# Doubling inverses of a gated delta rule: the first four levels stored in 32 columns per head, the second product's weights placed by ScalarE in zeroed tiles

## Chip, cores and metric

One Trainium2 chip, eight cores, one program on all of them. The time is device microseconds of the slowest core; the kernel before has a median of 679.02 us over three runs. All data are fp32.

## What is computed

The reference is one layer of a hybrid block: a gated delta rule (GDN) in both directions, an attention with low-rank keys and a differential attention over 1024 latent and 256 context tokens, joined by an output projection. The part that matters here is the triangular inverse inside each chunk of the delta rule:

```python
dec = jnp.where(incl, jnp.exp(jnp.where(incl, diff, 0.0)), 0.0)
kb = kc * bc[..., None]
a_mat = jnp.where(strict, jnp.einsum('nbhik,nbhjk->nbhij', kb, kc) * dec, 0.0)
eye = jnp.eye(GDN_CHUNK, dtype=a_mat.dtype)
t_mat = lax.linalg.triangular_solve(eye + a_mat, jnp.broadcast_to(eye, a_mat.shape),
                                    left_side=True, lower=True)
eg = jnp.exp(gam)[..., None]
u = t_mat @ (vc * bc[..., None])
w = t_mat @ (kb * eg)
```

The kernel uses chunks of 128 tokens, so each core needs inverses of 128 x 128 triangular matrices for four heads, for ten chunks and for the directions that each of them takes part in.

## The kernel before

Each core owns 128 query tokens. It projects its tokens (lines 670 to 760), convolves and normalizes keys, queries and values (to about 360 us), forms the inverses, and then runs the recurrence interleaved with both attentions and the output projection (after 533 us). Every engine has its own hand-written program; semaphores tie them together, and the order of the code is the order on the engine. Nothing is scheduled by a tool. All SBUF lies in one tensor, `arena`, cut into views by hand; `ps` is the PSUM with eight banks.

The inverses are made in seven jobs (`JOBS`), in two groups: group 0 has jobs 0 to 3, group 1 jobs 4 to 6. A job holds a lower and an upper triangular matrix (two chunks, or both directions of one chunk) in one 128 x 128 matrix per head, and works on four heads at once, 128 x 512 elements. `Q` and `P` are the inverse built so far and its transpose, `At` the matrix to invert. One level doubles the size of the inverted diagonal blocks, from 2 to 128 in six levels (0 to 5). A level of one job:

- GpSimd (POOL) writes `M`, a masked `P` (L2118), and for even jobs `N`, a masked `Q` (L2123); for odd jobs VectorE writes `N` (L1834).
- TensorE: `by_at`, `At` as weights times `M`, four products, one per head (L918).
- VectorE masks the result into `X` (L1839, `mask_x`).
- TensorE: `by_n`, `N` as weights times `X` (L930), and `X` as weights times `N` (L937), four products each.
- VectorE subtracts the first from `P` (L1848) and the second from `Q` (L1851), `update`.

In a level all jobs' `by_at` stand ahead of all jobs' `by_n` on TensorE. Level 0 is woven into a run-up: row values by TensorE (L819), exponents by VectorE (L1705), exponentials and weights by ScalarE (L1355, L1360) and POOL (L2100, L2105), key products by TensorE (L905), the weighing into `At` by VectorE (`prepare`, L1810 to L1819, with the first `Q`), a transpose on TensorE (L911, `turn_q`) and a copy of it to `P` by ScalarE (L1367). Group 1's run-up also holds the output of group 0's late jobs (VectorE L1791, L1794; POOL L2087). An fp32 product appears in the trace as two records of LDWEIGHTS and MATMUL, here called passes; a transpose as one.

Of the kernel before, what the change touches and what calls it, by code (L numbers as in the profile page):

```python
# [21 lines left out]
P = 128  # L22
# [54 lines left out]
MASKS = ["neg_f", "neg_b"] + [f"sib{b}" for b in LEVELS] + [f"alt{b}" for b in LEVELS[1:]]  # L77
# [7 lines left out]
def hybrid_block(nc, x, halo_in, ctx_in, cols_d, const_d, masks_d, rope_d, ada_w, ada_g, gate_rows, w_in, w_uq, w_uk, w_uv, w_out,  # L85
                 out):
    es = ExitStack()
    with es:
# [39 lines left out]
        def per_head(ap):  # L128
            return ap.unsqueeze(2).broadcast_to([P, H, P])

# [144 lines left out]
        iv = [[inv_buf(b) for b in (0, 10, 20, 30)], [inv_buf(b) for b in (0, 10, 41)]]  # L275
# [5 lines left out]
        LAST_UPD = 2 * 6 * len(JOBS)  # L281

        def n_mask(g, lev, s):

            by_dve = s % 2 == 1
            count = sum(1 for gg, group in enumerate(INVERSES) for ll in range(6) for ss in range(len(group))
                        if (gg, ll, ss) <= (g, lev, s) and (ss % 2 == 1) == by_dve)
            return sm["n_dve" if by_dve else "n_pool"], count
# [18 lines left out]
        def need_state(eng, m):  # L307
# [89 lines left out]
            at_done qk_done q_step tr_mm p_done m_done n_pool n_dve x_mm xs_done pq_mm upd u_mul  # L397
# [304 lines left out]
        def _(pe):  # L702
# [186 lines left out]
            for g, group in enumerate(INVERSES):  # L889
# [18 lines left out]
                def turn_q(s, q):  # L908
                    pe.wait_ge(sm["q_step"], 2 * (q + 1))
                    for h in range(H):  # L910
                        last = tr(ps[:, 2 * s, h * P:(h + 1) * P], q_of(q)[:, h * P:(h + 1) * P], ident)  # L911
                    last.then_inc(sm["tr_mm"], 1)

                def by_at(lev, s):
                    n = inv_index(g, lev, s)
                    pe.wait_ge(sm["m_done"], n + 1)
                    for h in range(H):
                        last = mm(ps[:, 2 * s, h * P:(h + 1) * P], iv[g][s]["At"][:, h, :], iv[g][s]["M"][:, h, :],  # L918
                                  start=True, stop=True)
                    last.then_inc(sm["x_mm"], 1)  # L920

                def by_n(lev, s):
# [3 lines left out]
                    pe.wait_ge(*n_mask(g, lev, s))  # L926
                    both_ways = lev < 5 or JOBS[q][0] == "pair"
# [5 lines left out]
                    if lev == 0 and JOBS[q][1] == OWN:  # L933
# [8 lines left out]
                for s, q in enumerate(group):  # L942
                    turn_q(s, q)
                    if s >= 1:
                        by_at(0, s - 1)
                    if s >= 2:
                        by_n(0, s - 2)
                by_at(0, last_s - 1)
                by_n(0, last_s - 2)
                by_n(0, last_s - 1)  # L950
                for lev in range(1, 6):
                    for s in range(len(group)):
                        by_at(lev, s)
                    for s in range(len(group)):
# [1328 lines left out]
```

## Time and profile before

| | |
|---|---|
| median of 3 runs | 679.02 us (678.92 to 679.51) |
| profiled execution, its own time | 681.14 us |
| span of its slowest core (6), first to last instruction | 679.3 us |
| spans of the eight cores | 675.5 to 679.3 us |
| mean granted TensorE clock, eight cores | 0.969 to 0.975 |
| PE, DVE, ACT, POOL busy | 90%, 55%, 26%, 27% of the span |
| inverses, group 0 and group 1 | about 373 to 455 us, 455 to 533 us |

PE is TensorE's matmuls, PEld its weight loads, DVE VectorE, ACT ScalarE. L918 is line 918 of the kernel. A granted clock of 1.00 is 2.4 GHz, 0.50 is 1.2 GHz. In a timeline, the brackets at a row's end give how long the engine was idle before and who released it. In a table of stretches, "(x96)" counts instructions.

### The profile page before, as it was taken

To read this page: it belongs to the slowest core of one execution; us is meant where nothing else is said; L and a number is where in the kernel's file an instruction comes from. 1 tells how busy PE (TensorE), PEld (TensorE's weight loads), DVE (VectorE), ACT (ScalarE), POOL (GpSimd) and SP (SyncE) were. 2 spreads that over 40 slices of the span, in tenths; PEclk is the share of its full clock that TensorE was granted. 3 is DMA by queue.
4 is the path that set the end of the run, shared out by engine and by line. 5 is a ranking of instruction groups with operands and counts; after the bars stand their busy time and mean duration, and the time that the engine had idled before them with its cause. 6 is when DMAs were issued, how large, how long until landed. Compare 5 with 4: busy or idle time off the path is not lost. (4 is left out here: it accounts for less than half of the span.)

```text
span 679.3 us, 8313 instructions; the slowest of 8 cores (675.5 to 679.3 us)
## 1 busy us (share of the span) xinstructions
PE 613.0 (90%) x3384; PEld 439.5 (65%) x3384; DVE 372.6 (55%) x624; ACT 174.9 (26%) x315; POOL 180.8 (27%) x156
## 2 busy tenths in 40 slices
PE   2989999999899999999998699994699889978885
PEld 2955555555655665555567699994699666856672
DVE  2711100101416535875467998989688775467762
ACT  5512200310301344424526300012000223333320
POOL 0000004110000121220101767545778562212200
PEclk9979999999999999999999799997699999989999
DMA  8997622201562110210110000000000002243000
GB/s 260 327 331 228 209 70 62 63 30 33 137 231 62 63 45 19 62 32 31 32 56 22 1 1 1 1 1 1 0 1 2 0 1 94 88 160 94 1 1 31
DMA packets 10599, 48.96 MB, mean 72 GB/s; under 512 B 1184, under 2 KB 1568, under 8 KB 8640
## 3 DMA queue, kind: packets, MB, share of 16 engines
q1 hardware_dynamic: 10560, 48.42, 22.6%
q8 instruction: 27, 0.44, 0.3%
q14 instruction: 12, 0.10, 0.0%
HBM read 45.27 MB, written 3.15 MB: 71 GB/s over the span
## 5 line engine op out<-in xcount | busy, mean ns | idle before, releaser
L692 PE MATMUL ps<-arena 128*128 128x512 f32 (+4 forms) x768 | 236.8, 465 | 0.0
L692 PEld LDWEIGHTS ps<-arena 128*128 128x128 f32 x768 | 130.5, 190 | 97.8 <-issue 90.2
L2118 POOL TENSOR_TENSOR arena<-arena 128x512 f32<-128x512 f32 x42 | 56.7, 1360 | 30.0 <-DVE arena L1848 22.1
L1724 DVE SCALAR_TENSOR_TENSOR arena<-arena,cols 128x1312 f32<-128x1312 f32 (+1 forms) x48 | 57.0, 1188 | 1.7
L918 PE MATMUL ps<-arena 128*128 128x128 f32 x336 | 44.8, 289 | 9.0 <-POOL arena L2118 9.0
L918 PEld LDWEIGHTS ps<-arena 128*128 128x128 f32 x336 | 42.0, 203 | 10.6 <-POOL arena L2118 10.6
L2046 POOL TENSOR_TENSOR arena<-arena 128x1024 f32<-128x1024 f32 (+1 forms) x4 | 5.6, 1402 | 158.0 <-PE ps L782 158.0
L937 PE MATMUL ps<-arena 128*128 128x128 f32 x336 | 45.0, 279 | 0.0
L930 PE MATMUL ps<-arena 128*128 128x128 f32 x312 | 43.1, 282 | 0.0
L937 PEld LDWEIGHTS ps<-arena 128*128 128x128 f32 x336 | 41.6, 195 | 0.2 <-DVE arena L1839 0.2
L1574 DVE TENSOR_TENSOR arena<-ps,arena 128x512 f32<-128x512 f32 (+1 forms) x6 | 3.3, 558 | 68.6 <-PE ps L782 37.6
L683 PE MATMUL ps<-arena 128*128 128x512 f32 (+1 forms) x96 | 39.1, 561 | 1.8 <-DVE arena L1504 1.8
L930 PEld LDWEIGHTS ps<-arena 128*128 128x128 f32 x312 | 39.2, 197 | 0.8 <-DVE arena L1839 0.7
L670 PE MATMUL ps<-arena 128*128 128x128 f32 (+1 forms) x176 | 24.2, 294 | 12.6 <-DVE arena L1466 12.4
L2123 POOL TENSOR_TENSOR arena<-arena 128x512 f32<-128x512 f32 x24 | 33.7, 1404 | 0.0
L1851 DVE TENSOR_TENSOR arena<-arena,ps 128x512 f32<-128x512 f32 x42 | 28.7, 685 | 6.6 <-PE ps L937 6.6
L670 PEld LDWEIGHTS ps<-arena 128*128 128x128 f32 (+1 forms) x176 | 22.6, 204 | 14.2 <-issue 12.7
L683 PEld LDWEIGHTS ps<-arena 128*128 128x128 f32 x96 | 18.8, 202 | 19.5 <-issue 18.3
L2156 POOL TENSOR_TENSOR arena<-arena,gates 128x512 f32<-128x512 f32 x11 | 15.1, 1377 | 56.9 <-DVE arena L1888 55.0
L1848 DVE TENSOR_TENSOR arena<-arena,ps 128x512 f32<-128x512 f32 x39 | 26.7, 686 | 5.1 <-PE ps L930 4.6
L1839 DVE TENSOR_TENSOR arena<-ps,arena 128x512 f32<-128x512 f32 x42 | 26.5, 678 | 5.4 <-PE ps L918 5.4
L1247 ACT ACTIVATE arena<-ps 128x1024 f32<-128x1024 f32 x6 | 6.1, 1023 | 80.4 <-PE ps L692 53.8
(268 smaller groups left out, 871.9 us busy)
## 6 DMA issues: line engine op xcount, KB each, us to landing
arena<-in_w_in SPq DMA_DIRECT2D x30, 512.0 KB, 3.7
arena<-in_ada_w SPq DMA_DIRECT2D x8, 1024.0 KB, 26.5
arena<-in_x SPq DMA_DIRECT2D x9, 512.0 KB, 10.4
arena<-in_ada_g SPq DMA_DIRECT2D x2, 2048.0 KB, 10.7
arena<-in_w_out SPq DMA_DIRECT2D x8, 512.0 KB, 6.6
dk_spill<-arena SPq DMA_DIRECT2D x1, 1280.0 KB, 10.8
dv_spill<-arena SPq DMA_DIRECT2D x1, 1280.0 KB, 15.1
arena<-dk_spill SPq DMA_DIRECT2D x1, 1280.0 KB, 5.4
```

Source lines behind the costliest of these rows:

```text
L670: last = nc.tensor.matmul(ps[:, 4 + q % 4, at:at + r], xin[0:r, t, k * P:(k + 1) * P], rs_diag[0:r, t, 0:r], start=True, stop=True)
L683: last = nc.tensor.matmul(ps[:, 3 * i + bank, at:at + w], w_ring[:, i, k * P:(k + 1) * P], hT[:, k, s:s + w], start=(k == 0), stop=(k == K ...
L692: last = nc.tensor.matmul(ps[:, 3 * parity + bank, at:at + w], w_ring[:, i % W_RING, k * P:(k + 1) * P], hT[:, k, s:s + w], start=(k == 0) ...
L918: last = mm(ps[:, 2 * s, h * P:(h + 1) * P], iv[g][s]["At"][:, h, :], iv[g][s]["M"][:, h, :], start=True, stop=True)
L930: last = mm(ps[:, 2 * s, h * P:(h + 1) * P], iv[g][s]["N"][:, h, :], iv[g][s]["X"][:, h, :], start=True, stop=True)
L937: last = mm(ps[:, 2 * s + 1, h * P:(h + 1) * P], iv[g][s]["X"][:, h, :], iv[g][s]["N"][:, h, :], start=True, stop=True)
L1724: op = V.scalar_tensor_tensor(out=dst[:, 0:n], in0=src[:, j:j + n], scalar=wj, in1=dst[:, 0:n], op0=ALU.mult, op1=ALU.add)
L1839: V.tensor_tensor(iv[g][s]["X"], h3(ps[:, 2 * s, :]), heads(cst(f"sib{LEVELS[lev + 1]}")), ALU.mult).then_inc(sm["xs_done"], 1)
L1848: V.tensor_tensor(iv[g][s]["P"], iv[g][s]["P"], h3(ps[:, 2 * s, :]), ALU.subtract).then_inc(sm["upd"], 1)
L1851: V.tensor_tensor(q_of(q), q_of(q), ps[:, 2 * s + 1, :], ALU.subtract).then_inc(sm["upd"], 1 if both_ways else 2)
L2118: G.tensor_tensor(b["M"], b["P"], mask, ALU.mult).then_inc(sm["m_done"], 1)
L2123: G.tensor_tensor(b["N"], h3(q_of(q)), mask, ALU.mult).then_inc(sm["n_pool"], 1)
```

## The change

Levels 0 to 3 (`DENSE = 4` is the first that stays as it was) make blocks of at most 32 x 32 on the diagonal, so `P`, `Q`, `M`, `X` are stored in 32 columns per head there (128 x 128 elements in all, `p_c`, `q_c`, `m_c`, `x_c`). The weights stay 128 x 128: `tmp` is `At` with all but its 32 x 32 diagonal blocks masked off (POOL), and `N` is a tile that POOL fills with zeros once and into whose diagonal blocks ScalarE copies the masked `Q` at each level, one copy per block of 32 partitions (`place_n`). Only the product `N` times `X` is made; `Q` is VectorE's 32 x 32 transpose of the updated `P`, and so is the first `P` from the first `Q` (TensorE's transpose L911 goes away). At level 4 the 32 columns are spread to full tiles: `Q` by VectorE, `M` and `N` by POOL, and the new `P` by ScalarE (a copy with the sign turned, then the four old diagonal blocks). From level 4 on the odd jobs' `N` is by VectorE only in level 5. The masks are stored in the new form too.

```diff
@@ TensorE
                 def by_at(lev, s):
+                        if lev < DENSE:
+                            last = mm(ps[:, 2 * s, h * BLK:(h + 1) * BLK], iv[g][s]["tmp"][:, h, :],
+                                      m_c(q)[:, h * BLK:(h + 1) * BLK], start=True, stop=True)
...
@@ by_n
+                    if lev < DENSE:
+                        for h in range(H):
+                            last = mm(ps[:, 2 * s, h * BLK:(h + 1) * BLK], iv[g][s]["N"][:, h, :],
+                                      x_c(q)[:, h * BLK:(h + 1) * BLK], start=True, stop=True)
+                        last.then_inc(sm["pq_mm"], 2)
+                        return
...
-                    turn_q(s, q)
@@ ScalarE
+                def place_n(lev, s):
+                    q = group[s]
+                    act.wait_ge(sm["n_small"], small_index(g, lev, s) + 1)
+                    for b in range(P // BLK):
+                        rows = slice(b * BLK, (b + 1) * BLK)
+                        op = A(iv[g][s]["N"][rows, :, rows], h32(n_c(q))[rows], ACT.Copy)
+                    op.then_inc(sm["n_act"], 1)
+
                 for s, q in enumerate(group):
-                    act.wait_ge(sm["tr_mm"], q + 1)
...
-                    A(iv[g][s]["P"], ps[:, 2 * s, :], ACT.Copy).then_inc(sm["p_done"], 1)
+                    act.wait_ge(sm["at_done"], total(n_at, q + 1))
+                    for b in range(P // BLK):
+                        rows = slice(b * BLK, (b + 1) * BLK)
+                        op = A(h32(x_c(q))[rows], iv[g][s]["At"][rows, :, rows], ACT.Copy)
+                    op.then_inc(sm["at_c"], 1)
+                    if s >= 2:
+                        place_n(0, s - 2)
+                place_n(0, len(group) - 2)
+                place_n(0, len(group) - 1)
+                for lev in range(1, DENSE):
+                    for s in range(len(group)):
+                        place_n(lev, s)
+                for s, q in enumerate(group):
+                    n = inv_index(g, DENSE, s)
+                    act.wait_ge(sm["pq_mm"], 2 * n + 1)
+                    A(iv[g][s]["P"], h3(ps[:, 2 * s, :]), ACT.Copy, scale=-1.0).then_inc(sm["p_upd"], 1)
+                    act.wait_ge(sm["p_upd"], p_updates(g, DENSE, s) - 1)
+                    for b in range(P // BLK):
+                        rows = slice(b * BLK, (b + 1) * BLK)
+                        op = A(iv[g][s]["P"][rows, :, rows], h32(p_c(s))[rows], ACT.Copy)
+                    op.then_inc(sm["p_upd"], 1)
@@ VectorE
-                    V.tensor_tensor(Qc, b["At"], heads(cst("sib1")), ALU.mult).then_inc(sm["q_step"], 1)
...
-                    V.tensor_tensor(Qc, heads(ident), Qc, ALU.subtract).then_inc(sm["q_step"], 1)
+                def first_step(s, q):
+                    dve.wait_ge(sm["at_c"], q + 1)
+                    V.tensor_tensor(h32(x_c(q)), h32(x_c(q)), small_cst("sib1"), ALU.mult).then_inc(sm["q_step"], 1)
+                    dve.wait_ge(sm["q_step"], 3 * q + 1)
+                    V.tensor_tensor(h32(q_c(q)), small_cst("ident"), h32(x_c(q)), ALU.subtract
+                                    ).then_inc(sm["q_step"], 1)
+                    dve.wait_ge(sm["q_step"], 3 * q + 2)
+                    V.transpose(p_c(s), q_c(q)).then_inc(sm["q_step"], 1)
...
+                    if lev < DENSE:
+                        dve.wait_ge(sm["pq_mm"], 2 * n + 2)
+                        V.tensor_tensor(p_c(s), p_c(s), ps[:, 2 * s, 0:P], ALU.subtract).then_inc(sm["p_upd"], 1)
+                        dve.wait_ge(sm["p_upd"], p_updates(g, lev, s))
+                        V.transpose(q_c(q), p_c(s)).then_inc(sm["q_upd"], 1)
+                        return
...
+                    weigh(s, q)
+                    if s >= 1:
+                        first_step(s - 1, group[s - 1])
...
+                    if lev == DENSE:
+                        for s, q in enumerate(group):
+                            dve.wait_ge(sm["q_upd"], q_updates(g, lev - 1, s))
+                            V.tensor_tensor(cells(h3(q_of(q))), spread(q_c(q)), cell_mask("diag32"), ALU.mult
+                                            ).then_inc(sm["q_upd"], 1)
@@ GpSimd
+                    pool.wait_ge(sm["gb_mm"], q + 1)
+                    G.memset(b["N"], 0.0)
...
+                            pool.wait_ge(sm["at_done"], total(n_at, q + 1))
+                            G.tensor_tensor(b["tmp"], b["At"], heads(cst("diag32")), ALU.mult)
+                            pool.wait_ge(sm["q_step"], 3 * (q + 1))
...
+                        if lev < DENSE:
+                            op = G.tensor_tensor(h32(m_c(q)), h32(p_c(s)), small_cst(name), ALU.mult)
+                        elif lev == DENSE:
+                            op = G.tensor_tensor(cells(b["M"]), spread(p_c(s)), cell_mask(name), ALU.mult)
```

In the changed kernel `by_at` is L980 (32 columns) and L983, `by_n` L994 (32 columns), L1001 and L1008, ScalarE's block copies are L1443 (of `At`), L1436 (`place_n`) and L1459 (of `P`, with its copy L1455), POOL's full mask is L2230, its masks are L2235 and L2246 (32 columns), L2237 and L2249 (level 4).

TensorE, level 1 of group 0 in the kernel before, from its first `by_at`:

```order
L918 MATMUL ps<-arena 128x128 x16
L930 MATMUL ps<-arena 128x128 x4
L937 MATMUL ps<-arena 128x128 x4
L930 MATMUL ps<-arena 128x128 x4
L937 MATMUL ps<-arena 128x128 x4
L930 MATMUL ps<-arena 128x128 x4
L937 MATMUL ps<-arena 128x128 x4
L930 MATMUL ps<-arena 128x128 x4
```

TensorE in the changed kernel, group 0 from level 0 to the start of level 4:

```order
L980 MATMUL ps<-arena 128x32 x12
L994 MATMUL ps<-arena 128x32 x4
L980 MATMUL ps<-arena 128x32 x4
L994 MATMUL ps<-arena 128x32 x12
L980 MATMUL ps<-arena 128x32 x16
L994 MATMUL ps<-arena 128x32 x16
L980 MATMUL ps<-arena 128x32 x16
L994 MATMUL ps<-arena 128x32 x16
L980 MATMUL ps<-arena 128x32 x16
L994 MATMUL ps<-arena 128x32 x16
L983 MATMUL ps<-arena 128x128 x16
L1001 MATMUL ps<-arena 128x128 x4
```

A level's 48 products have become 32, all with 32 columns, from level 0 to level 3; the next 128-column products are level 4's.

ScalarE in the run-up of group 0 before, up to the next group's rows:

```order
L1355 ACTIVATE arena<-arena 128x1024 x2
L1360 ACTIVATE arena<-arena,gates 128x128 x8
L1355 ACTIVATE arena<-arena 128x1024 x2
L1360 ACTIVATE arena<-arena,gates 128x128 x8
L1367 ACTIVATE arena<-ps 128x512 x4
```

The same place in the changed kernel (up to the first job's `P` of level 4):

```order
L1423 ACTIVATE arena<-arena 128x1024 x2
L1428 ACTIVATE arena<-arena,gates 128x128 x8
L1423 ACTIVATE arena<-arena 128x1024 x2
L1428 ACTIVATE arena<-arena,gates 128x128 x8
L1443 ACTIVATE arena<-arena 32x128 x12
L1436 ACTIVATE arena<-arena 32x4x32 x4
L1443 ACTIVATE arena<-arena 32x128 x4
L1436 ACTIVATE arena<-arena 32x4x32 x60
L1455 ACTIVATE arena<-ps 128x512
L1459 ACTIVATE arena<-arena 32x4x32 x4
```

ScalarE's four copies have become 16 block copies in the run-up and 16 per level, behind all exponentials and weights of the group.

## Rows read from the trace of the kernel before

**Rows 1.** The page of before, part 1: busy us, share of span, instructions.
```profile
PE 613.0 (90%) x3384; PEld 439.5 (65%) x3384; DVE 372.6 (55%) x624; ACT 174.9 (26%) x315; POOL 180.8 (27%) x156
```

**Rows 2.** Stretches: us, busy PE, PEld, DVE, ACT, POOL (instructions), PEclk, DMA share, GB/s.
```profile
34.60:39.90 5.30, 4.34 (x32) 3.70 (x28) 1.70 (x5) 1.58 (x4) 0.00 (x0) 1.00 0.99 329
...
39.90:46.70 6.80, 5.95 (x7) 2.52 (x8) 0.70 (x2) 1.39 (x2) 0.00 (x0) 0.50 1.00 334
...
381.20:391.50 10.30, 6.87 (x34) 6.57 (x33) 10.06 (x12) 0.60 (x1) 5.61 (x4) 0.50 0.01 2
...
402.50:413.99 11.49, 11.24 (x96) 10.87 (x96) 10.41 (x15) 0.00 (x0) 7.88 (x6) 1.00 0.00 1
...
466.50:487.00 20.50, 7.26 (x31) 6.46 (x32) 16.26 (x21) 1.79 (x3) 12.47 (x10) 0.50 0.00 0
...
636.00:648.00 12.00, 10.89 (x83) 9.47 (x82) 7.66 (x11) 3.79 (x9) 4.15 (x4) 1.00 0.01 1
```

**Rows 3.** Timeline of group 0: start, us, instructions, [idle before, releaser].
```profile
399.04 2.84 PE L918 MATMUL ps<-arena 128*128 128x128 f32 x24
...
402.50 0.97 PEld L918 LDWEIGHTS ps<-arena 128*128 128x128 f32 x8 [0.81 <-POOL arena L2118]
...
412.21 1.72 POOL L2118 TENSOR_TENSOR arena<-arena 128x512 f32<-128x512 f32 x1
...
413.99 1.16 PE L918 MATMUL ps<-arena 128*128 128x128 f32 x8 [0.25 <-POOL arena L2118]
...
433.87 2.84 PE L918 MATMUL ps<-arena 128*128 128x128 f32 x24
```

**Rows 4.** Timeline of group 1: levels 1 and 4 begin.
```profile
492.96 2.84 PE L918 MATMUL ps<-arena 128*128 128x128 f32 x24
...
517.27 2.84 PE L918 MATMUL ps<-arena 128*128 128x128 f32 x24
```

**Rows 5.** Timeline: products with 32, 4 and 64 moving columns.
```profile
34.63 3.97 PE L670 MATMUL ps<-arena 32*128 32x32 f32 x24
...
38.33 0.53 PEld L722 LDWEIGHTS ps<-cols,arena 128*128 128x128 f32 x4
...
572.11 2.31 PEld L1066 LDWEIGHTS ps<-arena 128*128 128x128 f32 x20
```

**Rows 6.** Timeline of the two run-ups.
```profile
375.74 2.45 ACT L1360 ACTIVATE arena<-arena,gates 128x128 f32<-128x128 f32 x8
...
380.94 0.68 DVE L1810 TENSOR_TENSOR arena<-ps,arena 128x512 f32<-128x512 f32 x1
...
386.12 1.83 PEld L918 LDWEIGHTS ps<-arena 128*128 128x128 f32 x8
...
471.87 1.12 PE L911 MATMUL ps<-const,arena 128*128 128x128 f32 x4 [7.45 <-DVE arena L1819]
...
477.31 2.93 POOL L2087 TENSOR_TENSOR arena<-arena 128x512 f32<-128x512 f32 x2 [6.78 <-DVE arena L1794]
...
481.97 2.08 PE L918 MATMUL ps<-arena 128*128 128x128 f32 x8 [6.94 <-POOL arena L2118]
```

**Rows 7.** Timeline of weight loads: L1039 either side of a rising clock.
```profile
605.96 0.34 PEld L1039 LDWEIGHTS ps<-arena 128*128 128x128 f32 x1 [0.52 <-issue]
...
606.66 0.19 PEld L1039 LDWEIGHTS ps<-arena 128*128 128x128 f32 x1 [0.36 <-issue]
```

**Rows 8.** Single lines: xcount, duration ns min/median/max, first and last start, forms.
```profile
L2068 POOL TENSOR_TENSOR arena<-arena x8: 398/398/400, 222.3 to 293.1; 128x128 f32<-128x128 f32 x8
...
L2118 POOL TENSOR_TENSOR arena<-arena x42: 1255/1276/1766, 378.7 to 525.6; 128x512 f32<-128x512 f32 x42
...
L2131 POOL MEMSET arena<- x1: 951/951/951, 541.0 to 541.0; 128x1024 f32 x1
...
L1204 ACT ACTIVATE arena<-arena x8: 301/309/310, 233.3 to 328.9; 128x128 f32<-128x128 f32 x8
...
L1466 DVE TENSOR_SCALAR arena<-const,small x11: 278/282/290, 11.7 to 28.1; 128x128 f32<-128x128 f32 x11
```

More of the change, by code:

```diff
@@ L280, in inv_index, with p_c, q_c @@
             return 6 * sum(len(q) for q in INVERSES[:g]) + lev * len(INVERSES[g]) + s
-        LAST_UPD = 2 * 6 * len(JOBS)
-        def n_mask(g, lev, s):
-            by_dve = s % 2 == 1
-            count = sum(1 for gg, group in enumerate(INVERSES) for ll in range(6) for ss in range(len(group))
-                        if (gg, ll, ss) <= (g, lev, s) and (ss % 2 == 1) == by_dve)
+        def p_c(s):
+            return view(51 + 0.5 * s, H * BLK)
+        def q_c(q):
+            return view(191, H * BLK) if JOBS[q][1] == OWN else view(iv_base(q) + 6, H * BLK)
@@ new lines, in x_c, with m_c, iv_base, updates @@
+        def x_c(q):
+            return q_of(q)[:, 0:P]
+        def m_c(q):
+            return q_of(q)[:, P:2 * P]
+        def iv_base(q):
+            g = 0 if q in INVERSES[0] else 1
+            return BASES[g][INVERSES[g].index(q)]
+        def updates(g, lev, s, of_p):
+            if of_p:
+                each = lambda gg, ll, ss: (2 if ll == DENSE else
+                                           1 if ll < 5 or JOBS[INVERSES[gg][ss]][0] == "pair" else 0)
+                return sum(each(gg, ll, ss) for gg, group in enumerate(INVERSES) for ll in range(6)
+                           for ss in range(len(group)) if (gg, ll, ss) <= (g, lev, s))
+            before = 7 * sum(len(q) for q in INVERSES[:g])
+            return before + (lev + (lev >= DENSE)) * len(INVERSES[g]) + s + 1
@@ new lines, in p_updates, with q_updates, q_spread, n_by_dve @@
+        def p_updates(g, lev, s):
+            return updates(g, lev, s, True)
+        def q_updates(g, lev, s):
+            return updates(g, lev, s, False)
+        def q_spread(g, s):
+            return 7 * sum(len(q) for q in INVERSES[:g]) + DENSE * len(INVERSES[g]) + s + 1
+        LAST_Q = q_updates(1, 5, len(INVERSES[1]) - 1)
+        def n_by_dve(lev, s):
+            return s % 2 == 1 and lev > DENSE
+        def n_c(q):
+            return q_of(q)[:, 2 * P:3 * P]
+        def small_index(g, lev, s):
+            return DENSE * sum(len(q) for q in INVERSES[:g]) + lev * len(INVERSES[g]) + s
@@ L288, in n_mask @@
+        def n_mask(g, lev, s):
+            if lev < DENSE:
+                return sm["n_act"], small_index(g, lev, s) + 1
+            by_dve = n_by_dve(lev, s)
+            count = sum(1 for gg, group in enumerate(INVERSES) for ll in range(DENSE, 6) for ss in range(len(group))
+                        if (gg, ll, ss) <= (g, lev, s) and n_by_dve(ll, ss) == by_dve)
             return sm["n_dve" if by_dve else "n_pool"], count
@@ L941, in _ @@
                 last_s = len(group)
-                for s, q in enumerate(group):
-                    turn_q(s, q)
-                    if s >= 1:
-                        by_at(0, s - 1)
+                for s in range(last_s):
+                    by_at(0, s)
                     if s >= 2:
                         by_n(0, s - 2)
-                by_at(0, last_s - 1)
                 by_n(0, last_s - 2)
```

113 lines of the change are left out of this document (68 added, 45 removed).

## The prediction, made before the changed kernel ran

> **What bounds the kernel now.** I read the page first: TensorE is busy for 90% of the span, VectorE for 55%, the others for about a quarter [rows 1]. Then the table of stretches. The inverses run from about 373 to 533 us. In a level after the first (402.50 to 413.99) TensorE is nearly always busy, at the full clock (2.4 GHz); its clock is at half (1.2 GHz) in the two run-ups, 381.20 to 391.50 and 466.50 to 487.00 [rows 2]. Last, the timeline: one level of group 0 lasts from 402.50 to 413.99, 11.49 us, and TensorE's idle time before its last job is 0.25 us, spent on a POOL mask [rows 3]. A job is twelve products, 24 passes (an fp32 product is two records), and eight loads in a row last 0.97 us, so a pass is (0.97 - 0.19)/7 = 0.111 us (0.19 is one load alone [rows 7]); four jobs are 96 x 0.111 = 10.7 of the 11.49 us. In group 1 the levels start 8.1 us apart [rows 4], 72 passes x 0.111 = 8.0. So TensorE's passes are what a level costs, and POOL (7.88 busy of 11.49) and VectorE (10.41) are close behind [rows 2].
>
> **What the change removes.** In levels 0 to 3 it drops the second product (L937): 8 of 24 passes per job. It also narrows the moving side of the others to 32 columns, with weights still 128 x 128. Is a narrow pass shorter? The nearest rows: products with 64 moving columns load 20 weights in 2.31 us, 0.112 a pass; with 4 columns, 4 in 0.53 us, 0.113; with 128, 0.111 [rows 3, 5]. So at the full clock the width gives nothing: a pass is paced by its weights, and only the dropped product counts. At the full clock a level would be 64 x 0.111 = 7.1 us in group 0 and 48 x 0.111 = 5.3 in group 1.
>
> **At which clock they run.** This decides. The clock goes to half in each run-up, whatever the change does to it, since TensorE waits there for VectorE, 7.45 us in one piece in the second [rows 2, 6]. In before it comes back, at 391.50 and 487.00, once level 0's stream of 128-column products (L918, L930, L937) is running; the first stream began at 386.12, 5.4 us ahead of the rise [rows 6]. In after, levels 0 to 3 hold only 32-column products. No row shows a long stream of these. The nearest one is 34.60 to 39.90. Its 24 records of L670 are a mix (the loop turns one tile of 32 rows and two of 128 per step, so 8 passes have 32 columns and 16 have 128), then come 4 passes of 4 columns; TensorE was busy for 4.34 of the 5.30 us, and at 39.90 the clock fell to half [rows 2, 5]. Against it stands 636 to 648, where 40 of 83 passes had 64 columns (L1066), the others more, and the clock stayed full [rows 2]. The change's columns are narrower than 64 with nothing wide between, so I take the first row: half clock through levels 0 to 3 of both groups, and back only with level 4, whose products are 128 wide again.
>
> At half clock a pass with 128-column weights takes (1.83 - 0.34)/7 = 0.213 us [rows 6]. Those have 128 moving columns too, so they don't say which side paces them. A load standing alone does: on one line it is 0.34 us just before the clock rises at 606.5 and 0.19 just after [rows 7]. The load slows with the clock, so I take 0.213 for narrow passes as well; the bounds are 0.111 (the load's pace unchanged) and 0.213. The Trainium skill's page "TensorE: Matmul & The Clock Gate" (LDWEIGHTS) prices a load by its columns alone, about 107 ns for 128; by that estimate narrow passes would stay near 0.11 us at half clock. The two rows of line 1039 speak against it [rows 7].
>
> So a level is 64 x 0.213 = 13.65 us in group 0 (3.41 a job) and 48 x 0.213 = 10.2 in group 1. The other engines fit under that: POOL 8 masks of 128 x 128 at 0.40 = 3.2, ScalarE 16 block copies at about 0.30 = 4.8, VectorE 12 operations at about 0.28 = 3.4 [rows 8]. A 32-partition copy and VectorE's 32 x 32 transpose have no row; I price each like a 128 x 128 operation of its engine, and double that would still be covered at this clock (9.6 and under 7).
>
> **The sum, group 0.** *Run-up and level 0.* As before, ScalarE is busy with weights until 375.74 + 2.45 = 378.19 [rows 6]. Its four copies make 379.4, three small VectorE steps 380.4, where the third job's weighing began before too (380.94). Each job then costs VectorE about 1.0 us for its first steps (three at 0.28 and their waits for one another) in place of two full-width ones. POOL gets four memsets (half of 0.95 each) and four full masks (L2230, 1.27), which set M: 381.3, 384.8, 388.6, 391.1. TensorE: four jobs' two halves at 1.7 us each; by_at(0,3) starts at 392, three by_n follow, level 1 starts at 398.9 against 399.04: 0 us, within -4 and +3. *Levels 1 to 3*: 3 x 13.65 = 40.95 against 433.87 - 399.04 = 34.83 [rows 3]: +6.1. *Level 4*: POOL now writes all of M and N, 8 x 1.27, with up to 0.45 more each beside a VectorE spread (its mask takes 1.72 where VectorE is at work) [rows 3, 8]. It starts about 4.7 us before level 3 ends (three by_n of 1.7 each, less the update) and has the last M at +5.5; by_at starts at half clock, the clock returned 5.4 us after its stream of wide products began in before, so I put the return at about +5; the last by_at ends at +6.4 and by_n takes 64 x 0.111 = 7.1, so 13.5 to 14 against 11.49: +2.3 (late clock: up to +6.5, since 64 passes at half cost 13.6). *Level 5*: P comes from ScalarE by a full copy of about 0.6 (twice its 128 x 128 row) and 4 x 0.30 us, in place of VectorE's 0.68 [rows 6, 8]; most of it starts earlier than VectorE could, behind no masking, and I keep +0.7. Sum +9.1.
>
> **Group 1.** *Run-up*: POOL's first mask waits for the late inverses' output on VectorE, until 477.31 + 2.93 [rows 6]. That output now stands behind one cheaper first step and not two, nor behind a mask, about 2.9 us earlier; one full mask (1.27) is added. TensorE's first by_at starts at 479.4, not 481.97, and level 1 at about 490.4, not 492.96: -2.5. *Levels 1 to 3*: 30.7 against 517.27 - 492.96 = 24.31 [rows 4]: +6.4. *Level 4*: last M at +4.3, last by_at ends at +6.0, by_n 5.35 plus 0.5 at half clock, 11.9 against 8.1: +3.7. *Level 5*: +0.5. Sum +8.1.
>
> Together +17.2 us. Against the profiled execution (span 679.3, 681.14 with what lies around it) that is 698.4; the median of the runs is 679.02, 2.1 lower, so 696. Nothing after 533.65 us changes. The memsets cost nothing in group 1, where POOL waits 6.78 us for VectorE before 477.31 [rows 6]; in group 0 the 2 us of them are in the times above, and without that wait they would cost group 1 about 1.4.
>
> **The rivals.**
> *The full clock holds or returns in level 0.* For it: TensorE is not idle in these levels, and the 64-column rows kept the clock. Against it: the fall at 39.90. Then group 0 gains 4.2 in level 0 and 34.8 - 21.4 = 13.4, pays 3.5 in level 4 (POOL's eight masks leave TensorE waiting until about +7.4) and 0.7: -13.4; group 1 gains 5.7 and 24.3 - 16.0 = 8.3, pays 3.2 and 0.5: -10.3. 655 us. Yet the row from 34.60 to 39.90 has TensorE busy 82% of the time ahead of a fall [rows 2]. The Trainium skill's page "TensorE: Matmul & The Clock Gate" (Why this matters for your kernels) asks for continuous work without idle gaps to keep the clock up; by that rule the change would end here. Chance 0.11.
> *Half clock, but narrow passes stay at 0.11.* As above, with level 4 slower by some 2 us a group: about 659. Against it the two lone loads. Chance 0.04.
> *Full clock, but ScalarE's sixteen copies bind.* That needs over 7.1/16 = 0.45 us a copy; at 0.6, levels of 9.6 and 7.2 us, about 671. Chance 0.02.
> *The clock does not return in level 4.* POOL's gaps break up the wide products, and each group pays 4 to 6 us more: 704 to 708. Chance 0.05, on my side of the sign.
>
> **The numbers.** My case has 0.78 by itself: 696, with 686 (narrow passes at 0.19, or the run-ups' gain kept) to 706 (run-ups and level 4 each 2 to 3 us worse); with late clock 0.83. Range 686 to 708, which leaves out the faster rivals. About 0.2% (1.4 us) is what a measurement can tell from no change. Slower 0.82; the same 0.03, where a faster rival meets late clocks; faster 0.15.
>
> **What would show it.** Granted clock 0.5 from about 380 us without a break into level 4, and again from about 466 + 9; narrow passes 0.21 us apart; levels 1 to 3 some 13.6 and 10.2 us apart, with TensorE without idle; the last by_at of level 4 waiting for L2237. I am wrong if the clock is at 1.0 in levels 1 to 3, if narrow passes at half clock come faster than 0.2 us, or if TensorE waits there for ScalarE.

## The result: slower by 2.9%, and the profile after

| | before | after |
|---|---|---|
| median of four runs | 679.21 us | 699.13 us |
| ratio, 95% interval | | 1.0288 (1.0270 to 1.0306) |
| span of the slowest core in the profiled execution | 679.3 us (core 6) | 696.2 us (core 3) |
| profiled execution, its own time | 681.14 us | 697.96 us |
| mean granted clock, eight cores | 0.969 to 0.975 | 0.904 to 0.913 |

Of the four runs of after one was disturbed (767.71 us); it is in the median and not in the ratio, by which after takes 698.8 us, 19.6 more than before. From the page of after, the row that answers to [rows 1], then the clock over the span in 40 slices, first of after and below it of before:

```profile
PE 626.1 (90%) x3132; PEld 456.4 (66%) x3132; DVE 323.7 (46%) x616; ACT 226.8 (33%) x483; POOL 161.7 (23%) x185
...
PEclk9999999999999999999998555797555999999999
...
PEclk9979999999999999999999799997699999989999
```

TensorE has 252 records fewer (224 passes of the dropped product and the 28 transposes of L911), yet is busy for 13.1 us more; the clock rows show why: two valleys at half, one for each group of inverses, where before had two short dips. The stretches of after on core 3, with the columns of [rows 2]:

```profile
378.70:443.50 64.80, 60.23 (x280) 59.97 (x281) 26.78 (x68) 22.85 (x75) 27.40 (x43) 0.50 0.00 1
443.50:477.70 34.20, 26.92 (x234) 26.16 (x232) 27.61 (x49) 14.13 (x32) 18.30 (x16) 1.00 0.00 1
477.70:539.10 61.40, 49.84 (x230) 49.28 (x231) 27.36 (x60) 19.29 (x62) 27.32 (x37) 0.50 0.00 1
...
397.36:411.02 13.66, 13.66 (x66) 13.66 (x66) 3.56 (x12) 4.92 (x17) 3.47 (x8) 0.50 0.01 2
...
499.42:509.66 10.24, 10.24 (x50) 10.24 (x50) 2.67 (x9) 3.69 (x13) 2.61 (x6) 0.50 0.00 0
```

The clock is at half from 378.7 to 443.5 and from 477.7 to 539.1 us. The fourth row is level 1 of group 0: TensorE has no gap in it, POOL is busy for 3.47 of 13.66 us, VectorE for 3.56, ScalarE for 4.92. Nothing but TensorE's own passes sets this time. The timeline of TensorE's products in group 0, to be held against [rows 3]:

```profile
397.36 2.96 PE L980 MATMUL ps<-arena 128*128 128x32 f32 x13
...
438.32 6.29 PE L983 MATMUL ps<-arena 128*128 128x128 f32 x32
446.16 1.16 PE L1001 MATMUL ps<-arena 128*128 128x128 f32 x8 [1.54 <-DVE arena L1938]
...
453.41 2.84 PE L983 MATMUL ps<-arena 128*128 128x128 f32 x24
457.84 1.16 PE L983 MATMUL ps<-arena 128*128 128x128 f32 x8 [1.59 <-POOL arena L2239]
...
464.19 1.06 PE L885 MATMUL ps<-const,arena 128*128 128x128 f32 x8
```

And in group 1, against [rows 4]:

```profile
499.42 5.31 PE L980 MATMUL ps<-arena 128*128 128x32 f32 x24
504.54 5.31 PE L994 MATMUL ps<-arena 128*128 128x32 f32 x24
...
530.14 3.76 PE L983 MATMUL ps<-arena 128*128 128x128 f32 x16
534.42 2.08 PE L983 MATMUL ps<-arena 128*128 128x128 f32 x8 [0.52 <-POOL arena L2237]
...
542.99 2.17 PE L983 MATMUL ps<-arena 128*128 128x128 f32 x16
```

A half of a level, 24 passes, starts 5.12 us after the one ahead of it: 0.213 us a pass. These two rows of before show where it went from level 4 to 5 in group 0 and where that group ended:

```profile
445.36 2.84 PE L918 MATMUL ps<-arena 128*128 128x128 f32 x24
...
455.06 1.17 PE L819 MATMUL ps<-const,arena 128*128 128x128 f32 x9
```

And in group 1:

```profile
525.40 2.84 PE L918 MATMUL ps<-arena 128*128 128x128 f32 x24
...
533.65 2.58 PE L1100 MATMUL ps<-arena 128*128 128x256 f32 x10 [0.85 <-DVE arena L1851]
```

The same points of after are 453.41, 464.19, 542.99 and 552.14 us. The first weighing of group 0 starts at 373.97 in before and at 372.69 in after, and from there the stages are, in us:

| stage | before | after | difference | predicted |
|---|---|---|---|---|
| group 0, weighing to level 1 | 25.07 | 24.67 | -0.4 | 0 |
| levels 1 to 3 | 34.83 | 40.96 | +6.1 | +6.1 |
| level 4 | 11.49 | 15.09 | +3.6 | +2.3 |
| level 5 | 9.70 | 10.78 | +1.1 | +0.7 |
| group 1, to level 1 | 37.90 | 35.23 | -2.7 | -2.5 |
| levels 1 to 3 | 24.31 | 30.72 | +6.4 | +6.4 |
| level 4 | 8.13 | 12.85 | +4.7 | +3.7 |
| level 5 | 8.25 | 9.15 | +0.9 | +0.5 |
| sum | | | +19.8 | +17.2 |

The stages account for the 19.6 us between the times of the two kernels. The two profiled spans differ by 16.9 us only, and the missing 2.9 us lie where the change does nothing: core 6 of before begins its weighing 1.3 us later than core 3 of after, and behind the inverses it takes 145.65 us against 144.06, with a dip of the clock from 603.1 to 606.5 that core 3 of after does not have.

### The profile page after: what moved, and what is told of

It is laid out like the page before. It is cut to its first block and busy times, and to the rows that moved or that the text cites. A ratio compares the mean times of both kernels' runs of the same rounds, so it can differ in the third digit from the quotient of the medians.

```text
span 696.2 us, 8005 instructions; the slowest of 8 cores (691.8 to 696.2 us)
## 1 busy us (share of the span) xinstructions
PE 626.1 (90%) x3132; PEld 456.4 (66%) x3132; DVE 323.7 (46%) x616; ACT 226.8 (33%) x483; POOL 161.7 (23%) x185
## 5 line engine op out<-in xcount | busy, mean ns | idle before, releaser
L758 PEld LDWEIGHTS ps<-arena 128*128 128x128 f32 x768 | 130.5, 190 | 97.8 <-issue 90.2
L980 PE MATMUL ps<-arena 128*128 128x32 f32 x224 | 50.4, 402 | 22.6 <-POOL arena L2235 22.5
L980 PEld LDWEIGHTS ps<-arena 128*128 128x128 f32 x224 | 49.1, 332 | 23.5 <-POOL arena L2235 23.5
L994 PE MATMUL ps<-arena 128*128 128x32 f32 x224 | 49.5, 401 | 0.0
L1436 ACT ACTIVATE arena<-arena 32x128 f32<-32x128 f32 x112 | 34.4, 308 | 44.6 <-POOL arena L2246 43.6
L994 PEld LDWEIGHTS ps<-arena 128*128 128x128 f32 x224 | 48.9, 333 | 0.0
L749 PEld LDWEIGHTS ps<-arena 128*128 128x128 f32 x96 | 18.3, 197 | 18.7 <-issue 17.5
L1492 ACT ACTIVATE arena<-ps,stat 128x1280 f32<-128x1280 f32 x12 | 15.9, 1327 | 37.6 <-DVE stat L2065 37.5
L1264 ACT ACTIVATE arena<-ps 128x512 f32<-128x512 f32 (+2 forms) x24 | 11.3, 508 | 43.2 <-PE ps L928 43.1
L2065 DVE TENSOR_REDUCE stat<-ps 128x1 f32<-128x1280 f32 x12 | 17.9, 1491 | 14.6 <-PE ps L1107 9.9
L2235 POOL TENSOR_TENSOR arena<-arena 128x128 f32<-128x128 f32 x28 | 12.8, 456 | 51.1 <-DVE arena L1946 46.6
L1946 DVE TENSOR_TENSOR arena<-arena,ps 128x128 f32<-128x128 f32 x28 | 8.1, 289 | 35.6 <-PE ps L994 35.6
L1936 DVE TENSOR_TENSOR arena<-ps,arena 128x128 f32<-128x128 f32 x28 | 8.0, 286 | 31.7 <-PE ps L980 31.7
```

What stands on the lines that cost most here:

```text
L749: last = nc.tensor.matmul(ps[:, 3 * i + bank, at:at + w], w_ring[:, i, k * P:(k + 1) * P], hT[:, k, s:s + w], start=(k == 0), stop=(k == K ...
L758: last = nc.tensor.matmul(ps[:, 3 * parity + bank, at:at + w], w_ring[:, i % W_RING, k * P:(k + 1) * P], hT[:, k, s:s + w], start=(k == 0) ...
L980: last = mm(ps[:, 2 * s, h * BLK:(h + 1) * BLK], iv[g][s]["tmp"][:, h, :], m_c(q)[:, h * BLK:(h + 1) * BLK], start=True, stop=True)
L994: last = mm(ps[:, 2 * s, h * BLK:(h + 1) * BLK], iv[g][s]["N"][:, h, :], x_c(q)[:, h * BLK:(h + 1) * BLK], start=True, stop=True)
L1264: A(dst[:, s // P:(s + w) // P, h * P:(h + 1) * P], ps[:, bank, 0:w].rearrange("p (c n) -> p c n", n=P), ACT.Copy, scale=0.5 if GDN_TILES[ ...
L1436: op = A(iv[g][s]["N"][rows, :, rows], h32(n_c(q))[rows], ACT.Copy)
```

## The experiments

Theory: with only narrow products (32 moving columns) TensorE's clock stays at half from the run-up to level 4, and a pass, paced by loading 128 columns of weights, then takes 0.213 us. Rival A: the handovers between POOL, VectorE and ScalarE set the levels, and the clock only follows. Rival B: the width of the moving side costs time of its own. All experiments are edits of after. Their ratios are to the kernel before, run beside them (its medians there were 679.6 to 680.1 us), and two experiments that were not run beside each other are best compared by their ratios; 0.001 of ratio is 0.7 us.

**128 moving columns.** Levels 0 to 3 keep their 32 columns of data, but each product reads them four times over; only the first 32 columns of the result are used.

```diff
+REPS = [4, 4, 4, 4]
...
+        def many(lev, ap, h):
+            one = ap[:, h * BLK:(h + 1) * BLK]
+            if REPS[lev] == 1:
+                return one
+            return one.unsqueeze(1).broadcast_to([P, REPS[lev], BLK])
...
-                            last = mm(ps[:, 2 * s, h * BLK:(h + 1) * BLK], iv[g][s]["tmp"][:, h, :],
-                                      m_c(q)[:, h * BLK:(h + 1) * BLK], start=True, stop=True)
+                            last = mm(many_out(lev, s, h), iv[g][s]["tmp"][:, h, :], many(lev, m_c(q), h),
+                                      start=True, stop=True)
```

`many_out` gives the place of the wider result in `ps`. by_n has the same edit, and VectorE reads the first 32 columns of each head's result. The runs with other widths change `REPS` only.

> The changed kernel with one edit: in levels 0 to 3 the moving side of every product is the head's 32 columns repeated four times, so 128 columns; only the first 32 of the result are read, and everything else stays. The number of passes, the weights, the copies and the masks are those of the changed kernel. My theory (the narrow products leave the clock at half, and a pass is paced by its 128-column weights): the clock comes back inside level 0 as it did before the change, at about 391 and 487 us, passes come 0.111 us apart, a level of group 0 takes 7.1 to 8 us and one of group 1 5.3 to 6; level 4 then waits for POOL's masks, and the whole takes about 656 us, 650 to 665, faster than the kernel before. Rival A (the handovers between POOL, VectorE and ScalarE set the levels, the clock only follows): the levels stay at 12 us or more and the time at 690 or more. Rival B (a moving side four times as wide costs time of its own): slower than the 699 us of the changed kernel.

Measured: 670.8 us, ratio 0.9871 (0.9854 to 0.9888). Four times the columns made the changed kernel 28 us faster. Stretches of its core 4 (run-up and level 0 at half clock, the full clock up to the dip in level 4, the dip, then the whole of level 2, and level 4):

```profile
381.00:394.70 13.70, 9.95 (x43) 9.36 (x44) 9.48 (x22) 8.28 (x28) 8.14 (x13) 0.50 0.00 1
394.70:425.40 30.70, 27.20 (x239) 26.63 (x238) 18.53 (x47) 14.05 (x46) 18.56 (x29) 1.00 0.01 1
425.40:432.20 6.80, 5.33 (x25) 5.33 (x26) 2.78 (x5) 1.45 (x4) 2.64 (x2) 0.50 0.00 0
...
404.24:411.38 7.14, 7.14 (x66) 7.14 (x65) 3.56 (x12) 4.91 (x17) 3.48 (x9) 1.00 0.01 2
418.53:437.54 19.01, 14.04 (x98) 13.47 (x97) 11.48 (x13) 5.91 (x16) 13.65 (x11) 0.82 0.01 1
```

The clock comes back in level 0, a level of group 0 takes 7.14 us, and POOL, VectorE and ScalarE do in it what they did in 13.66 us of after (3.48, 3.56, 4.91 us). That refutes rivals A and B. The weights, most of them zeros, are the same in both kernels, so they aren't the cause of the difference either. But the time is 6 us above my range: level 4 now lasts 19.0 us, and the clock falls again in it. The timeline of TensorE there:

```profile
418.53 1.06 PE L1000 MATMUL ps<-arena 128*128 128x128 f32 x8
420.19 1.16 PE L1000 MATMUL ps<-arena 128*128 128x128 f32 x8 [0.60 <-POOL arena L2254]
423.53 1.16 PE L1000 MATMUL ps<-arena 128*128 128x128 f32 x8 [2.18 <-POOL arena L2254]
426.87 2.08 PE L1000 MATMUL ps<-arena 128*128 128x128 f32 x8 [2.19 <-POOL arena L2254]
```

by_at follows POOL's masks, one job each 3.34 us, since M and N take 1.71 us each while VectorE spreads Q beside them (1.26 without). TensorE stands still for 5 us, and the last by_at, eight passes in 2.08 us, runs at half clock.

**64 moving columns**, the columns twice instead of four times.

> The same with the 32 columns repeated twice, so 64 moving columns in levels 0 to 3. My theory has no row that settles it: the clock stayed at full in a stretch of the kernel before where half of the products had 64 columns, so I lean to the clock coming back in level 0 or 1, later than with 128 columns, and a time of 656 to 675 us. If 64 columns are not enough either, the clock stays at half to level 4 and the time is 699 within 1.5 us, because a pass costs the same 0.213 us as with 32. Rival A expects 690 or more in both cases, rival B a time between those of 32 and 128 columns.

Measured: 699.6 us, ratio 1.0294 (1.0276 to 1.0312), as after. My lean was wrong: 64 columns don't bring the clock back; what came is the other case of the expectation (699 within 1.5). Core 6:

```profile
379.10:444.00 64.90, 60.15 (x279) 59.78 (x280) 26.79 (x69) 23.06 (x76) 27.26 (x44) 0.50 0.00 1
```

**128 columns in level 0 alone**, 32 in levels 1 to 3.

> 128 moving columns in level 0 only, 32 in levels 1 to 3. This tells whether narrow products merely fail to bring the clock back or also let it fall. My theory, from the fall at 39.90 us behind the 32-column products of the projection: the clock rises in level 0 and falls to half again early in level 1 or 2, so that levels 2 and 3 pass at 0.213 us; the time is 685 to 697 us. If narrow products keep a clock that was once full, levels 1 to 3 take 7.1 and 5.3 us and the time is 656 to 665, as with 128 columns everywhere. Rival A expects 699 within 2.

Measured: 686.8 us, ratio 1.0101 (1.0079 to 1.0124), inside my range. Core 3, its stretches, then the weight loads of level 1 (in these rows L997 is by_at, L1011 by_n):

```profile
380.00:393.70 13.70, 9.81 (x42) 9.22 (x43) 9.48 (x22) 8.28 (x28) 8.16 (x13) 0.50 0.00 0
393.70:400.50 6.80, 6.80 (x64) 6.80 (x62) 3.13 (x11) 4.37 (x15) 2.60 (x6) 1.00 0.01 2
400.50:438.10 37.60, 37.60 (x179) 37.60 (x179) 13.71 (x35) 9.84 (x32) 16.50 (x24) 0.50 0.00 1
```

```profile
396.07 3.65 PEld L997 LDWEIGHTS ps<-arena 128*128 128x128 f32 x32
399.65 6.16 PEld L1011 LDWEIGHTS ps<-arena 128*128 128x128 f32 x32
```

Both load rows belong to 32-column products. The first is at full clock: 32 passes in 3.65 us, (3.65 - 0.19)/31 = 0.112 us each, the same as with 128 columns. In the second the clock falls, at 400.5 us, with TensorE busy without a gap; on the other cores it falls between 397.4 and 399.4. So the 32-column products here neither brought the clock back nor held it.

**ScalarE's copies made twice**, 32-column kernel. The second set waits for the first:

```diff
                         op = A(iv[g][s]["N"][rows, :, rows], h32(n_c(q))[rows], ACT.Copy)
                     op.then_inc(sm["n_act"], 1)
+                    act.wait_ge(sm["n_act"], 2 * small_index(g, lev, s) + 1)
+                    for b in range(P // BLK):
+                        rows = slice(b * BLK, (b + 1) * BLK)
+                        op = A(iv[g][s]["N"][rows, :, rows], h32(n_c(q))[rows], ACT.Copy)
+                    op.then_inc(sm["n_act"], 1)
```

> The changed kernel (32 moving columns) with ScalarE's four block copies of N made twice for every job and level, one set behind the other (32 copies instead of 16 per level of group 0, 24 instead of 12 in group 1; the result is the same). My theory: at half clock they are covered, a copy takes 0.308 us, 32 are 9.9 us and their waits for one another some 0.4 more under a level of 13.65, and 24 are 7.4 under 10.2; only the last hand-over of level 0 may feel it: 699 to 701 us. Rival A (ScalarE's copies pace the levels): 1.26 us more for each job and level, over 20 us in all, 715 or more.

Measured: 699.0 us, ratio 1.0290 (1.0274 to 1.0306). Twice the copies cost nothing that a measurement can tell (after has 1.0288): at half clock ScalarE is well covered.

**Level 4: the spreads of Q behind the masking of X.** On top of the 128 columns. Until here the four spreads stood in one block ahead of the masking.

```diff
-                            V.tensor_tensor(cells(h3(q_of(q))), spread(q_c(q)), cell_mask("diag32"), ALU.mult
...
+                        for s in range(last_s):
+                            mask_x(lev, s)
+                            if s <= 1:
+                                spread_q(s)
+                        for s in range(last_s):
+                            if s + 2 < last_s:
+                                spread_q(s + 2)
+                            update(lev, s)
```

> 128 moving columns in levels 0 to 3, and one more edit: VectorE's spreads of Q for level 4 no longer stand in one block ahead of the first masking of X, but behind it (two between the maskings, the others between the updates; ScalarE's copy to P waits for them). With 128 moving columns alone, level 4 of group 0 lasted 19.0 us, and POOL's eight masks of 128 x 512 took 1.71 us each beside the spreads and 1.26 without. My theory: level 4 is bound by POOL's chain of M and N, so the edit is worth the part of 0.45 us that each mask loses to the spreads, some 2 to 3 us a group: 665 us, 661 to 669. Rival (VectorE's own place in the queue, the masking of X behind four spreads, is what bounds level 4): at least 5 us a group, 661 or less. The clock dips in level 4 may go or stay; going is worth 2 us a group more.

Measured: 665.4 us, ratio 0.9795 (0.9780 to 0.9811). The waits for POOL's masks shrink from 0.60, 2.18 and 2.19 us to 0.60, 1.73 and 1.75 and stay (core 4):

```profile
419.45 1.16 PE L999 MATMUL ps<-arena 128*128 128x128 f32 x8 [0.60 <-POOL arena L2265]
422.35 1.16 PE L999 MATMUL ps<-arena 128*128 128x128 f32 x8 [1.73 <-POOL arena L2265]
425.25 2.08 PE L999 MATMUL ps<-arena 128*128 128x128 f32 x8 [1.75 <-POOL arena L2265]
```

The time is where I expected it, but not for the reason given there alone. Level 4 of group 0 shrank by 0.5 us only (19.01 to 18.47 on core 4, with the dip still in it) and that of group 1 by 2.2 (15.49 to 13.32), where I had 2 to 3 for each; another 1.4 us went behind the inverses, where the dip of 3.4 us near 592 is gone. So the number was in part luck.

**And N of level 4 placed by ScalarE.** Its N too has only 32 x 32 blocks, so POOL masks 128 x 128 elements and `place_n` copies the blocks (the spread of Q now also waits for that copy):

```diff
-                        if lev < DENSE:
+                        if lev <= DENSE:
                             G.tensor_tensor(h32(n_c(q)), h32(q_c(q)), small_cst(name), ALU.mult
                                             ).then_inc(sm["n_small"], 1)
-                        elif lev == DENSE:
-                            G.tensor_tensor(cells(b["N"]), spread(q_c(q)), cell_mask(name), ALU.mult
-                                            ).then_inc(sm["n_pool"], 1)
...
-                for lev in range(1, DENSE):
+                for lev in range(1, DENSE + 1):
```

> The same, and N of level 4 made as in levels 0 to 3: POOL masks 128 x 128 elements (0.46 us in place of 1.26 to 1.71) and ScalarE copies the diagonal blocks into the zeroed tile (1.28 us a job). My theory (POOL's chain bounds level 4 at full clock): the last M is ready about 4.3 to 5 us into the level of group 0 and not 8.3, TensorE's by_at ends at 6 and the level lasts 13 us and not 19.0; in group 1 9.5 to 10.5 and not 15.5. The whole takes 659 us, 655 to 664. Rival (by_at of level 4 was held by something else, or the P that ScalarE now makes later costs it again in level 5): within 2 us of the run with the spreads late alone.

Measured: 656.8 us, ratio 0.9671 (0.9653 to 0.9688): 3.3% faster than the kernel before. Core 1, the stretch of full clock and level 4 of group 0 in it, then the run-up of group 1:

```profile
391.70:453.10 61.40, 55.03 (x483) 54.08 (x482) 42.29 (x95) 34.40 (x98) 33.96 (x47) 1.00 0.00 1
416.87:429.58 12.71, 11.31 (x99) 10.93 (x97) 9.12 (x13) 10.26 (x31) 9.33 (x10) 1.00 0.01 2
453.10:473.60 20.50, 8.88 (x38) 8.31 (x39) 13.09 (x23) 7.37 (x24) 12.23 (x15) 0.50 0.00 1
```

Level 4 takes 12.71 us and not 19.01, and the dip in it is gone, on all eight cores and in both groups. On core 1 TensorE's waits for POOL's masks are down to 0.48 and 0.93 us.

**The same two edits with 32 columns.**

> The changed kernel (32 moving columns) with the two edits of level 4 alone: spreads of Q behind the masking of X, and N of level 4 placed by ScalarE. This prices what the handovers of level 4 cost in the changed kernel itself. There by_n of level 4 began 7.84 us into the level in group 0, held 1.54 us by the masking of X behind the spreads, while by_at at half clock needs 32 x 0.213 = 6.8 us until the clock rises. My theory: 1 to 1.5 us in group 0 and 0.5 in group 1, where the passes at half clock cover POOL: 697 us, 695.5 to 698.5. Rival (the loss is in level 4's handovers and not in the clock): 690 or less.

Measured: 696.5 us, ratio 1.0251 (1.0235 to 1.0267), by the ratios 2.5 us below after. by_n of level 4 no longer waits (core 6; compare the row at 446.16 above), and level 4 lasts 452.82 - 439.39 = 13.4 us, not 15.09:

```profile
439.39 6.44 PE L982 MATMUL ps<-arena 128*128 128x128 f32 x32
445.67 1.06 PE L1000 MATMUL ps<-arena 128*128 128x128 f32 x8
...
452.82 0.39 PE L982 MATMUL ps<-arena 128*128 128x128 f32 x2
```

The same two edits are worth 14 us at 128 columns and 2.5 at 32: at half clock TensorE's own passes hide most of POOL's chain.

**96 columns**, with both edits of level 4.

> The kernel with both edits of level 4 and 96 moving columns in levels 0 to 3 (the 32 columns three times), where 128 gave 656.8 us and where the changed kernel with 32 columns and the same edits gave 696.5. A pass costs 0.111 us at full clock and 0.213 at half for any of these widths, so the time tells only whether the clock comes back: about 657 to 662 if 96 columns bring it back in level 0 or 1, about 696 if not. No row settles which; 64 columns did not. I lean to 657 to 662.

Measured: 660.4 us, ratio 0.9705 (0.9685 to 0.9726). 96 columns bring the clock back in level 0 of group 0 as 128 do. In group 1 they do so later, by_n of level 0 beginning at half (core 3):

```profile
470.29 4.84 PE L1010 MATMUL ps<-arena 128*128 128x96 f32 x24
```

where 128 columns took 3.12 us on seven cores and 4.21 on one. Six cores show one more dip of 3.4 us, between 578 and 585. The medians are 3.6 us apart, the ratios 2.3, with intervals that just meet; the later clock and the dip are part of this difference, and how much each is worth isn't shown.

**The clock kept through the run-up of group 1**, on top of 128 columns and both edits.

```diff
+                if g == 1:
+                    pe.wait_ge(sm["masks_in"], 16)
+                    pe.wait_ge(sm["q_upd"], q_updates(0, 5, 3))
+                    pe.wait_ge(sm["p_upd"], p_updates(0, 5, 3))
+                    for _ in range(15):
+                        mm(h3(ps[:, 6, :]), ident, masks[:, 0:4, :], start=True, stop=True)
```

> The kernel with both edits of level 4 and 128 moving columns, and one thing added: 15 products with 512 columns of a constant into a PSUM bank that nobody reads, on TensorE in the run-up of group 1, in the 14.3 us in which it waits for the first mask. At 0.43 us a pass they last 12.9 us and end before the mask at 464.0. My theory (the clock falls in a run-up because TensorE stands still there): the clock stays full from group 0 into group 1; level 0 then has its last by_at in 1.0 and its 24 passes of by_n in 2.8 us and not 1.9 and 4.2, so 2.4 us less, 654.4 us, 653 to 655.5. Rival A (the clock follows something else, for one the load of all engines): it falls at about 453 as before, and the products, slowed to 0.85 us a pass, reach 11 us past the mask, 665 or more. Rival B (the clock stays but level 0 waits for POOL anyway): 656.8 within 0.7.

Measured: 656.8 us, ratio 0.9653 (0.9633 to 0.9673), no gain clear of noise over the run without the products (656.8, 0.9671 with 0.9653 to 0.9688). The 2.4 us of my theory did not come; the number is rival B's. Core 5, TensorE's rows and the stretches from 394.5 us:

```profile
450.91 13.04 PE L1033 MATMUL ps<-arena,const 128*128 128x512 f32 x30
465.35 1.16 PE L996 MATMUL ps<-arena 128*128 128x128 f32 x8 [1.40 <-POOL arena L2270]
467.45 1.16 PE L996 MATMUL ps<-arena 128*128 128x128 f32 x8 [0.94 <-POOL arena L2270]
469.55 2.07 PE L996 MATMUL ps<-arena 128*128 128x128 f32 x8 [0.94 <-POOL arena L2270]
```

```profile
394.50:469.60 75.10, 68.79 (x516) 60.12 (x515) 53.00 (x112) 38.90 (x113) 44.44 (x57) 1.00 0.00 1
469.60:473.00 3.40, 3.40 (x16) 3.40 (x17) 0.00 (x0) 1.23 (x4) 0.31 (x1) 0.50 0.00 0
```

The clock did stay full through the run-up, on all eight cores, so this run's rival A (the clock follows the load of all engines) is out: the fall there goes away when TensorE is given 512-column products to fill the wait. But by_at then waits for POOL, 0.94 us a job, and in these waits the clock falls once more, for 3.4 us, here and on four other cores; on cores 2, 4 and 7 it stays. I had read the prize from core 1 of the run with both edits, whose clock came back late, at 473.6 us. On its seven other cores it came back between 465.8 and 469.1 us, ahead of by_n; core 0:

```profile
463.64 4.13 PE L996 MATMUL ps<-arena 128*128 128x128 f32 x16 [14.27 <-POOL arena L2264]
468.45 1.16 PE L996 MATMUL ps<-arena 128*128 128x128 f32 x8 [0.69 <-POOL arena L2264]
469.45 3.12 PE L1010 MATMUL ps<-arena 128*128 128x128 f32 x24
```

## Why the prediction held, and where it missed

The forecast was 696 us in a range of 686 to 708; measured were 699.1, or 698.8 by the ratio. The mechanism was right, one term of the sum was too small, and the choice on which all hangs was better founded afterwards than when it was made. By its own steps:

- **A pass is paced by its weights whatever the width.** Shown for 32 columns: such passes come every 0.112 us at full clock (the run with 128 columns in level 0 alone) and every 0.213 us at half.
- **The clock stays at half from the run-up to level 4.** Shown by the stretches of after, and by the runs at 128, 96 and 64 columns and the one with level 0 alone: the same engines do the same small work, and the levels take 7.14 or 13.66 us as the clock says. The Trainium skill's page "TensorE: Matmul & The Clock Gate" (Why this matters for your kernels) asks for continuous TensorE work without idle gaps. The run-ups agree with it, also in the test with the 15 products. The levels don't: from 397.36 to 411.02 TensorE was busy 13.66 of 13.66 us, and the clock stayed at 0.50; being busy with narrow products was not enough.
- **What I took this from.** The fall at 39.90 was weak evidence. Of its 24 passes of L670 only 8 had 32 columns, and the 18% of idle time in the stretch are the start of a pause of 1.81 us (38.94 to 40.75) in which the clock fell, so it could not tell narrow products from a pause. The core matters too: in after, two of the eight cores (0 and 4) keep the full clock through 39 to 47 us with the same products. The row that spoke against me, half of whose passes had 64 columns, did not decide it either, since a stream of 64 columns alone leaves the clock at half. A chance of 0.78 was more than these rows carried, and that the choice came out right is in part luck; the fall at 400.5 us in the run with 128 columns in level 0 alone, without a gap on TensorE, is the evidence that was missing.
- **A load slows with the clock.** Shown: 0.213 us a pass at half. The Trainium skill's page "TensorE: Matmul & The Clock Gate" (LDWEIGHTS) prices a load by its columns, an estimate of about 107 ns for 128; the spacing of the passes agrees at full clock (0.111 us) and not at half (0.213).
- **Levels 1 to 3.** +6.1 and +6.4 us, as worked out.
- **The other engines are hidden.** Shown: POOL 3.47, VectorE 3.56 and ScalarE 4.92 of 13.66 us, and twice the copies cost nothing. My guesses for operations without a row were near: the 32-partition copy takes 0.308 us (0.30), VectorE's transpose 0.311 (0.28), POOL's small mask 0.456 (0.40).
- **The run-ups.** -0.4 and -2.7 us for 0 and -2.5. The first by_at of the fourth job began at 390.54 and not 392, level 1 at 397.36 and not 398.9, but the weighing had begun 1.3 us earlier than in before too.
- **Level 4 was too cheap.** This is the term that missed: +3.6 and +4.7 us in place of +2.3 and +3.7. In group 0 the last by_at ended at +6.3 us into the level, as I had it, and without the wait for L2237 of POOL that I had named. But I had let by_n follow at once, and by_n waited 1.54 us for VectorE's masking of X, which stands behind the four spreads of Q (6.40 us in one block, from 439.11 us):

```profile
439.11 6.40 DVE L1981 TENSOR_TENSOR arena<-arena 128x512 f32<-128x512 f32 x4
...
443.25 1.71 POOL L2249 TENSOR_TENSOR arena<-arena 128x512 f32<-128x512 f32 x1
...
445.43 1.87 DVE L1938 TENSOR_TENSOR arena<-ps,arena 128x512 f32<-128x512 f32 x3
```

  I had priced the spreads as what slows POOL's masks, and not as a place in VectorE's own queue. With both edits of level 4 this wait went, and with it 1.7 us. In group 1 the wait for L2237 came as forecast, 0.52 us, but the clock returned 9.0 us after the level's first wide product (530.14 to 539.1) and not after 5, so that by_n ran partly at half: 48 passes from 536.29 to 542.99 took 6.70 us, against 5.35. This differs by core: on cores 1, 2, 3 and 6 it took 8.9 to 9.1 us, on cores 0, 4, 5 and 7 only 2.7 to 3.6, and there level 4 lasted 10.9 us (10.91 on core 0, 527.27 to 538.18) and not 12.85. Since the slowest core sets the time, the kernel pays for the late ones; my sum had one return for all. In group 0 the clock returned after 5.2 us on core 3, and after 2.6 to 5.9 on all.
- **Level 5.** +1.1 and +0.9 for +0.7 and +0.5: in group 0 the last by_at waits 1.59 us for M (L2239), where in before it waited 0.25 (448.45 us), as in level 1 [rows 3].
- **The rival with the full clock.** I gave 655 us for it. With the full clock in levels 0 to 3 alone the kernel takes 670.8, since level 4 then waits for POOL so long (last M at +8.3 us) that the clock falls again; I had put the wait at +7.4 and left out the fall. It took the two edits of level 4 to come to 656.8, so the 655 of this rival was too cheap by the same stage as my own forecast. So the change's copies and small masks are not what made it slow: they are hidden, and the clock took back more than the dropped product gave.

What stays open: how the 2.3 to 3.6 us by which 96 columns are slower than 128 are made up, and why the clock's return after the first wide product of group 1 took some 3 us on four cores and 9 on the others.

## What to carry to other kernels

Narrowing the moving side of an fp32 product below its 128-column weights saved TensorE nothing here, and it took the clock away; padding the moving side back to 128 columns by reading the same columns four times was free and turned 2.9% slower into 1.3% faster. When a kernel's middle part gets faster, read the next stage's producers at the new pace: the same two edits of level 4 gave 2.5 us at half clock and 14 at full. Before pricing an idle or a late clock, look at it on all cores, as the prize read from one core was not there on the seven others.

## What the runs showed of the hardware

- With 128 columns in level 0 and 32 behind it, TensorE was busy for 37.60 of 37.60 us (400.5 to 438.1) at a granted clock of 0.50: the busy share alone doesn't tell the clock. With otherwise equal code 32 and 64 moving columns left it at half for the whole of levels 0 to 3; 96 and 128 brought it back in level 0, on every core.
- A weight load of 128 columns follows the granted clock (alone 0.19 us at full and 0.34 at half [rows 7]), and so does the pass that it paces: 0.111 to 0.112 us at full and 0.213 at half, for 32, 64 and 128 moving columns alike.
- At the same place of one run (level 4 of group 1 in after) the clock came back between 2.7 and 9.1 us after the first wide product, by core.
- A copy over 32 partitions (32 x 128 elements) costs ScalarE 0.308 us, as much as one over 128 partitions (0.309 [rows 8]).
- A POOL mask of 128 x 512 took 1.26 us alone and 1.71 beside VectorE's spreads.
